# Routing blocks stored in quarters between the weight loads, and the routing rounds written out

**Trace summary.** One profiled execution on the slowest core, in us unless ns is written; L12 is line 12 of the kernel. 1 busy time (PEld: TensorE's weight loads), 2 busy tenths in 40 slices (PEclk: granted clock), 3 DMA queues, 4 the chain that ended last, 5 costly groups with the idle time before them and its releaser, 6 DMA issues.

```text
span 3352.6 us, 52576 instructions
## 1 busy us (share of the span) xinstructions
PE 3176.5 (95%) x16946; PEld 2795.0 (83%) x16946; DVE 2494.5 (74%) x4216; ACT 1337.3 (40%) x2351; POOL 1101.5 (33%) x625
## 2 busy tenths in 40 slices
PE   7999999999899999999999999999897999999999
PEld 5887799888788888888877877999887888888877
DVE  4555499888588888887646545999875888988876
ACT  4433432344344444343344333324443343443334
POOL 3443345300143343341044434443001343343310
PEclk9999999999999999999999999999998999999999
DMA  3211244587889999999632113446778999999895
GB/s 110 80 50 57 101 132 134 180 310 270 320 313 344 341 341 335 329 343 324 205 102 76 50 60 109 133 133 232 290 270 297 332 327 336 345 335 338 320 329 204
DMA packets 242602, 774.09 MB, mean 231 GB/s; under 512 B 19584, under 2 KB 124160, under 8 KB 207360
## 3 DMA queue, kind: packets, MB, share of 16 engines
q1 hardware_dynamic: 205568, 503.53, 43.1%
q0 software_dynamic: 36864, 268.45, 21.6%
HBM read 689.59 MB, written 82.31 MB: 230 GB/s over the span
## 4 chain that ended last, share of the span: by engine, by line
PE 45%; DVE 16%; issue 12%; DMA 12%; DVEq 9%; ACT 4%; POOL 1%; ACTq 0%; SPq 0%; POOLq 0%
PE PS L462 13%; PE PS L464 13%; PE PS L463 13%; DVEq L1553 7%; DMA RAW<-in_peer_u 6%; DMA VRAW<-in_peer_v 5%; DVE ROWS L1467 4%; DVE VLO L1539 4%; DVE X L1473 3%; DVEq L1500 2%; PE PS L642 2%; DVE OB L1501 2%; ACT VHI L1064 1%; DVE WLO L1542 1%; ACT RH L854 1%
## 5 line engine op out<-in xcount | busy, mean ns | idle before, releaser
L462 PE MATMUL PS<-XH,RH 128*128 128x384 f32 (+1 forms) x2720 | 982.6, 361 | 33.9 <-ACT GEL L1056 22.7
L1587 POOL TENSOR_TENSOR RL<-RAW,RH 128x1024 fp32r<-128x1024 f32 x298 | 742.9, 2502 | 737.3 <-ACT RH L854 736.7
L464 PE MATMUL PS<-XH,RL 128*128 128x384 f32 (+1 forms) x2720 | 956.7, 352 | 4.5 <-issue 4.5
L463 PE MATMUL PS<-XL,RH 128*128 128x384 f32 (+1 forms) x2720 | 956.1, 352 | 0.0
L1621 POOL DMA_INDIRECT ROWS<-in_peer_rows,LIST x256 | 290.5, 1135 | 1349.1 <-DVE X L1473 1308.0
L462 PE MATMUL PS<-VHI,WHI 128*128 128x512 f32 x1536 | 607.2, 395 | 38.8 <-DVE WLO L1542 38.8
L463 PE MATMUL PS<-VLO,WHI 128*128 128x512 f32 x1536 | 603.8, 393 | 0.0
L464 PE MATMUL PS<-VHI,WLO 128*128 128x512 f32 x1536 | 603.6, 393 | 0.0
L462 PEld LDWEIGHTS PS<-XH,RH 128*128 128x128 f32 x2720 | 516.9, 190 | 62.3 <-issue 23.3
L464 PEld LDWEIGHTS PS<-XH,RL 128*128 128x128 f32 x2720 | 515.0, 189 | 33.8 <-issue 5.3
L463 PEld LDWEIGHTS PS<-XL,RH 128*128 128x128 f32 x2720 | 516.8, 190 | 26.9
(11 more groups left out here) (235 smaller groups left out, 3323.1 us busy)
## 6 DMA issues: line engine op xcount, KB each, us to landing
RAW<-in_peer_u SPq DMA_DIRECT2D x256, 512.0 KB
VRAW<-in_peer_v SPq DMA_DIRECT2D x256, 512.0 KB
RAW<-in_stream SPq DMA_DIRECT2D x128, 512.0 KB
route_dram<-STAGE SPq DMA_DIRECT2D x16, 3072.0 KB, 11.3
GC<-route_dram SPq DMA_DIRECT2D x64, 768.0 KB, 10.3
gelu_dram<-GS SPq DMA_DIRECT2D x152, 192.0 KB, 3.7
GB<-gelu_dram SPq DMA_DIRECT2D x32, 768.0 KB
GEL<-gelu_dram SPq DMA_DIRECT2D x6, 768.0 KB, 7.7
```

What stands on the lines that cost most here:

```text
L462: pe.matmul(acc, sh, mh, start=first, stop=False)
L463: pe.matmul(acc, sh, ml, start=False, stop=False)
L464: return pe.matmul(acc, sl, mh, start=False, stop=last)
L1587: pool.tensor_tensor(RL[:, k % 4, :], RAW[:, k % 2, :], RH[:, k % 4, :].bitcast(F32), ALU.subtract).then_inc(S.low_part, 1)
```

**Old kernel.**

| what | value |
|---|---|
| median of three runs | 3362.61 us |
| the profiled execution | 3354.41 us, span 3352.6 us |
| PE busy / DVE / ACT / POOL | 95% / 74% / 40% / 33% |
| granted TensorE clock, mean | 0.98 |
| route_dram<-STAGE | x16, 3072 KB each, 11.3 us to landing |
| DMA share and rate, 825 to 853 us | 0.87, 314 GB/s |
| PE waits on ACT STAGE / on ACT GEL / at L747 for nothing shown | 25.6 us / 22.7 us / 7.5 us |

**Task.**

```python
def one(x):                                        # x: 128 tokens
    q = (x @ wq).reshape(C, PEER_HEADS, 2, PEER_HALF)
    s = jnp.einsum('chpk,hpnk->chpn', q, sub_keys)
    top_s, top_i = lax.top_k(s, K)                 # K = 16
    cand = top_s[:, :, 0, :, None] + top_s[:, :, 1, None, :]
    best_s, best_j = lax.top_k(cand.reshape(C, PEER_HEADS, K * K), K)
    i1 = jnp.take_along_axis(top_i[:, :, 0], best_j // K, axis=-1)
    i2 = jnp.take_along_axis(top_i[:, :, 1], best_j % K, axis=-1)
    e = i1 * N_KEYS + i2
    g = jax.nn.softmax(best_s, axis=-1)
    u = jnp.take(expert_u, e, axis=0)
    h = jax.nn.gelu(jnp.einsum('cd,chkd->chk', x, u))
    v = jnp.take(expert_v, e, axis=0)
    return jnp.einsum('chk,chkd->cd', g * h, v)
```

**Change tried.** The store of a routing block is cut into four transfers of 32 keys (768 KB) each. Instead of all at once at the end of its round, they are issued in the next round, one behind each of the first four U loads. The last block, which has no next round, is stored behind the loop: one quarter, then a U load, then the three others; the U load after that is issued ahead of the wait for the stores. ScalarE waits for four transfers instead of one before it writes a STAGE buffer again. On TensorE and SyncE the loop of two trips becomes two loops of one trip each, so that all eight rounds are in the code.

```diff
-                def store_routing(b, s):
-
-
-                    sp.wait_ge(S.routing_taken, count(l, "routing_taken", 12 * b + 12))
-                    sp.dma_start(route[b], STAGE[s][:]).then_inc(sems[f"routing_stored{s}"], 16)
+                def store_routing(b, piece):
+
+
+                    keys = slice(NK // 4 * piece, NK // 4 * (piece + 1))
+                    if piece == 0:
+                        sp.wait_ge(S.routing_taken, count(l, "routing_taken", 12 * b + 12))
+                    sp.dma_start(route[b, :, keys], STAGE[b % 2][:, keys, :]).then_inc(sems[f"routing_stored{b % 2}"], 16)
...
-                with sp.Fori(0, 2) as i:
-                    for r in range(4):
-                        for k in range(5):
-                            f = FIRST + 4 + 20 * i + 5 * r + k
-                            slot = (FIRST + 5 * r + k) % 4
-                            load_experts(J_U + f, f, slot % 2)
-                            store_gelu(f - 4, slot)
-                        store_routing(4 * i + r, r % 2)
+                for half in range(2):
+                    with sp.Fori(0, 1):
+                        for b in range(4 * half, 4 * half + 4):
+                            for k in range(5):
+                                f = FIRST + 4 + 5 * b + k
+                                load_experts(J_U + f, f, f % 2)
+                                if b > 0 and k < 4:
+                                    store_routing(b - 1, k)
+                                store_gelu(f - 4, f % 4)
...
+                store_routing(7, 0)
+                load_next(2)
+                for piece in range(1, 4):
+                    store_routing(7, piece)
                 load_gelus_of_first()
-                load_next(2)
+                load_next(3)
                 routing_kept()
                 load_routing_of_first()
                 position(0, 0)
                 position(0, 1)
-                load_next(3)
...
-                with pe.Fori(0, 2) as i:
-                    for r in range(4):
-                        for g in range(12):
-                            n = 48 * i + 12 * r + g
+                for i in range(2):
+                    with pe.Fori(0, 1):
+                        for r in range(4):
+                            for g in range(12):
+                                n = 48 * i + 12 * r + g
...
-                        act.wait_ge(sems[f"routing_stored{s}"], count(l, f"routing_stored{s}", 16 * (2 * i + r // 2)))
+                        act.wait_ge(sems[f"routing_stored{s}"], count(l, f"routing_stored{s}", 64 * (2 * i + r // 2)))
```

More of the change, by code:

```diff
@@ L101 @@
     mix_high=8, key_scores=16, key_scores_taken=16, best_shifted=8, best_exp=1, choice_ready=1,
-    choice_transposed=3, onehots_ready=48, routed=96, routing_taken=96, routing_stored0=64,
-    routing_stored1=64, v_loaded0=1024, v_loaded1=1024, v_high=128, v_low=128, gelu_done=128, weighted=128,
+    choice_transposed=3, onehots_ready=48, routed=96, routing_taken=96, routing_stored0=256,
+    routing_stored1=256, v_loaded0=1024, v_loaded1=1024, v_high=128, v_low=128, gelu_done=128, weighted=128,
     weighted_high=128, weighted_low=128, routing_loaded0=256, routing_loaded1=256, pair_done=64, output_done=2 * DT,
@@ L417, in routing_kept @@
                     for s in range(2):
-                        sp.wait_ge(sems[f"routing_stored{s}"], count(l, f"routing_stored{s}", 64))
+                        sp.wait_ge(sems[f"routing_stored{s}"], count(l, f"routing_stored{s}", 256))
                         apart(sp)
@@ L736, in _ @@
                     fill(f, J_U + f, f % 4, 6 + f % 2)
-                with pe.Fori(0, 2) as i:
-                    for r in range(4):
-                        for g in range(12):
-                            n = 48 * i + 12 * r + g
[L742 to L755, removed]
+                for i in range(2):
[3 more added lines that the diff above has]
+                                n = 48 * i + 12 * r + g
+                                pe.wait_ge(S.onehots_ready, count(l, "onehots_ready", 24 * i + 6 * r + g // 2 + 1))
+                                pe.wait_ge(S.routing_taken, count(l, "routing_taken", n - 1))
+                                for t in range(4):
+                                    for p in range(2):
+                                        m = pe.matmul(PS[:, 4 + g % 2, t * P:(t + 1) * P], OAE[:, g // 2 % 2, 0, g % 2 * 4 + t, :],
+                                                      OB[:, g // 2 % 2, p, g % 2 * 4 + t, :], start=p == 0, stop=p == 1)
+                                m.then_inc(S.routed, 1)
+                                for j in range(5):
+                                    ks = [s % KD for s in STEPS[g] if s // KD == j]
+                                    if ks:
+                                        f = FIRST + 5 * r + j
+                                        fill(20 * i + f, J_U + 20 * i + f, f % 4, 6 + f % 2, ks)
```

**Predicted.** The prediction took TensorE as the engine to feed in the routing stage. Gains of 19 us from rounds and 3 us at the exit make 22 us per layer, 44 us for two: 3319 us, range 3298 to 3346.

**After the run.** Change in run time: -1.2%.

The changed kernel takes 3316.30 us (median of four runs, 3309.84 to 3320.95), the kernel before on the same chip 3356.56 us (3343.44 to 3367.0). The ratio is 0.9884, 95% interval 0.9845 to 0.9924. In the two profiled executions the spans are 3318.2 and 3352.6 us.

A forecast was written before the change was run, and what follows sets the result against it.

The forecast's parts named there:

- That a U load behind the big store stalls a round: Routing stage: the U load queued behind a 3 MB store needs 13.27 us to land; two RAW buffers cover about two blocks.
- 28 us a round instead of the floor of 27.3 us: Routing stage: rounds fall from 30.7 to 28 us, best traced round being 27.3 us; seven rounds gain 19 us per layer.
- The loop's jump as the cause of the 37.2 us of the middle round: TensorE's loop, middle round: 37.2 us from standing still at the jump, then running thinly behind the store; writing out removes the jump.
- 3 us per layer gained at the exit: Stage end: the 16.86 us U load lands several us earlier, last quarters about 2 us later; counted as +3 us.
- The sum, 44 us: Whole kernel: 22 us gained per layer, 44 us for two layers taken as alike, all on TensorE's path.
- The way to slower, a last quarter that isn't out of STAGE in time: ScalarE wants STAGE before the last quarter lands: 4 us lost in each of 14 rounds, about 3395 us; slower by over 0.5%: 0.04.

**Why the prediction was right in size, and where its steps were not.**

The prediction was 3319 us (3298 to 3346), faster with a chance of 0.84; the measured time is 3316.30 us, 0.9884 (0.9845 to 0.9924) of before. The main cause of the gain is that the routing block no longer goes out as 3 MB in one burst, but in pieces with a U load between them. With the four quarters issued back to back the kernel took 3360.0 us, with the same quarters issued behind four U loads (and the exit of before) 3306.47 us on the same chip, and the routing stages, from the first to the last copy into STAGE, fell from 243.2 and 242.5 us to 214.5 and 213.8 us. The second run also had SyncE's rounds written out; but with the quarters back to back all rounds were long, 29.4 to 33.3 us in the first layer, and not only the one at SyncE's jump.

- **That a U load behind the big store stalls a round: right.** With the 3 MB in one burst the slowest U load took 12.3 us to land, ScalarE idled 36.1 us for U loads in a stage, and TensorE then idled for ScalarE's copies. With quarters between the loads the slowest of the changed kernel took 6.6 us in the same stretch, and TensorE was busy for 209.10 of 210 us. The way to TensorE, over ScalarE's in-order work and the two PSUM banks of the routing, was not in the prediction. Nor was the granted clock: of the 24.6 and 29.0 us that the stages gained, TensorE's idle time made 17.3 and 19.7 us, and 7.3 and 9.3 us were the same matmuls done at a mean granted clock of 0.97 and 0.96 before and 1.00 after.
- **28 us a round instead of the floor of 27.3 us: too careful.** The step said that the DMA engines, busy for 0.87 of a stretch, would keep part of the gain from coming. The rounds took 27.1 us with a DMA share of 0.86. The stages gained 24.6 and 29.0 us where 19 us were counted. Part of this is that the layers were taken as alike: before, the seven rounds of the second layer took 219.6 us and those of the first 214.6 us. A share of 0.87 cost nothing once no load was over its slack; the slack lies above 8.8 us, since with two halves of 1.5 MB the slowest load took 8.8 us and the stages were as short.
- **The loop's jump as the cause of the 37.2 us of the middle round: right for the round, but not a gain to be had by itself.** With the quarters in place and TensorE's loop put back, the round at the jump took 34.6 and 36.2 us instead of 27.8 us: TensorE waited 4.15 us in the first layer, and in the 4 us from 760 to 764 us its granted clock was 0.55. The stages were 5.8 and 7.8 us longer, where the prediction counted 9.2 us per layer (37.2 less 28). The whole time doesn't show these 13.6 us: it was 3309.26 us (3304.94 to 3313.22), and 3306.47 us on the same chip with the loop written out and the exit of before. With the rounds written out on TensorE and the stores left whole, the middle round fell to 30.0 and 28.9 us, but the other rounds of the first layer grew by as much, with ScalarE waiting 34.6 us instead of 26.9 us for U loads, and the kernel took 1.0012 (0.9986 to 1.0037) of before, a gain of some 5 us at most. So the quarters come first: with TensorE's loop left as it was they brought 40.0 of the 53.6 us of the stages. The Trainium skill, "Runtime: NRT & Kernel Launch", section "Instruction fetch mechanics", says that a taken branch to a page that isn't loaded stops the engine until the page has been fetched; the 4.15 us without a releaser behind the jump, and their absence when the code was written out, agree with it.
- **3 us per layer gained at the exit: the sign was wrong.** From the last copy into STAGE to the third load of GC, the tile into which the routing is read back, the changed kernel took 58.8 and 57.9 us, before 54.6 and 54.7 us, a loss of 4.2 and 3.2 us. The U load that had taken 16.86 us did land sooner, after 9.0 us. The term that failed is the other one: the last quarters were to land about 2 us later, and the wait for them ended 22.2 and 22.8 us behind the last copy instead of 15.3 and 15.2 us, about 7.0 and 7.5 us later, so that the chain ran over the last quarter (14.18 us) and the reading back. Cutting the store is most of that delay: with the quarters back to back in one burst and the exit of before the wait ended 21.2 and 20.2 us behind the last copy, with whole stores 15.8 and 16.9 us. The new order of the exit adds 2.3 and 2.5 us to the wait; that it adds to the time isn't shown, as the kernel with TensorE's loop put back has the same order and took 56.4 and 56.3 us from the last copy to the third load of GC, against 56.5 and 56.7 us with the exit of before.
- **The sum, 44 us, came out near the 40.3 us between the medians because errors cancel.** In the profiled executions the stages brought 53.6 us where 38 us were counted, and the exits cost 7.4 us where a gain of 6 us was counted. The rest of the 34.4 us between the spans, 11.8 us of loss, lies in code that the change doesn't touch and that varied by as much between the runs of the experiments; the profiled executions aren't the medians. That 3319 us and 3316.30 us are only 2.7 us apart is luck too: the prediction started from 3362.61 us, and a fourth run of the kernel before has brought its median to 3356.56 us.
- **The way to slower, a last quarter that isn't out of STAGE in time, didn't come.** ScalarE waited for a store once in the two layers together, for 0.3 us. The price set on it was also added up a little low: 56 us of loss less the jump's 19.8 us (37.2 less 27.3, twice) gives about 3399 us, not 3395 us.

**What to carry to other kernels.**

When a large store and small loads with little buffering share the DMA engines, cut the store and put the pieces between the loads; cutting alone does nothing (3360.0 us), and another queue for the whole store does little (0.9971 of before), while two pieces between the loads were enough. Look at the slowest landing of the loads in the stage, not at the median: the median rose here from 3.9 us with quarters back to back to 5.3 us in the changed kernel, while the slowest fell from 12.3 to 6.6 us and the stage became 28 us shorter. Count the granted clock too: a third of what the stages gained was matmuls that no longer ran at the lower clock. And what is gained by taking one stall away alone may be less than its round shows: without the jump the middle round was 7 us shorter, and the whole time was the same.

**What was not expected of the hardware.**

A queue of its own didn't protect the loads. With the 3 MB stores on ScalarE's queue, U loads of 512 KB on SyncE's queue still took 13.11 and 13.19 us, as long as behind the store in one queue (13.27 us). The store's queue moved 50.33 MB in 2304 packets, 21.8 KB each, while SyncE's moved 453.20 MB in 203264, 2.2 KB each. If the DMA engines take turns by packets, the store gets the larger part of the bytes; that is a reading of these counts, and a store in small packets on its own queue wasn't tried. The Trainium skill, "DMA: Bandwidth & Descriptors", section "Queues, rings and completion order", says that each DMA engine alternates between the queues with work packet by packet; the late loads of this run agree with it and don't prove it, nor is it shown that the packets counted here are the packets meant there.

The rest of the kernel, which is the same code in all eight profiled executions, varied more than some of the effects looked for: the stretch from the third to the last load of GC, summed over both layers, took from 1374.2 us (two halves) to 1396.7 us (the changed kernel), and was 1390.1 us before. Only lengths of the stage itself, and not the whole time, can tell a difference of 10 us here.
